# Moving one cached row from the differential stage to the last stage

## The edit

The third row of the differential stage becomes the first of two rows in the last stage. The three slots in which the samples' output is made move back by two or three, and the load of the last rows' results waits for both of them.

```diff
 DIFF_PLAN = [
     (spread(0, [2, 2, 1, 2, 1, 2, 1, 2, 1, 2]), 9, spread(14, [1, 0, 1, 1, 1, 1, 1, 1, 1])),
     (spread(23, [2, 1, 2, 1, 2, 1, 2, 1, 0, 1, 2, 1]), 34, spread(39, [1] * 8)),
-    (spread(48, [1, 2, 1, 2, 1, 2, 1, 2, 1, 2, 1]), 58, spread(63, [1, 1, 2, 2, 1, 1])),
 ]
...
-AT_WEIGHTS = 51
-AT_OUTPUT = 53
-AT_GATE = 57
-OUT_ROWS = Rows(7, 4, [(spread(2, [1, 0, 1] * 8), 25, spread(31, [1, 0] * 8))], OUT_SLOTS, [])
+AT_WEIGHTS = 54
+AT_OUTPUT = 56
+AT_GATE = 59
+OUT_PLAN = [
+    (spread(0, [1] * 16), 15, spread(20, [1, 0] * 8)),
+    (spread(16, [1, 1, 1, 0] * 5 + [1]), 36, spread(41, [1] * 8)),
+]
+OUT_ROWS = Rows(6, 4, OUT_PLAN, OUT_SLOTS, [])
...
-                if q == R.own[0] + 3:
+                if q == R.own[-1] + 3:
                     at = slice(R.first, NS)
-                    sp.wait_ge(R.row_stored, 32)
+                    sp.wait_ge(R.row_stored, 32 * R.count)
```

## The computation

```python
past_k = cache_k[l][page_table].reshape(DEC_BATCH, past, H_DIFF, 2, DH_DIFF)
past_v = cache_v[l][page_table].reshape(DEC_BATCH, past, H_DIFF, DV_DIFF)
k_all = jnp.concatenate([past_k, dk], axis=1)
v_all = jnp.concatenate([past_v, dv], axis=1)
# diff_attend, for every sample:
s = jnp.einsum('bqhcd,bkhcd->bhcqk', q, k) * (DH_DIFF ** -0.5)
p = jax.nn.softmax(s, axis=-1)
a = p[:, :, 0] - lam * p[:, :, 1]
return jnp.einsum('bhqk,bkhe->bqhe', a, v)
```

## Where the time went without the edit

| what | value |
|---|---|
| time, median of 3 runs | 1746.12 us (1745.63 to 1750.31) |
| the profiled execution, its time | 1756.91 us |
| its span | 1755.1 us |
| busy: TensorE, VectorE, ScalarE, GpSimd | 89%, 57%, 37%, 56% |
| last block's work of the differential stage ends on TensorE | 1476.9 us |
| first transpose of the last stage | 1488.7 us |
| TensorE busy, 1150 to 1250 us | 97.75 of 100 us |
| TensorE busy, 1250 to 1350 us | 90.01 of 100 us |
| TensorE busy, 1400 to 1477 us | 54.90 of 77 us |
| TensorE busy, 1477 to 1532 us | 31.99 of 55 us |
| TensorE busy, 1532 to 1606 us (DMA share 0.60, 202 GB/s) | 74.00 of 74 us |
| TensorE busy, 1606 to 1630 us | 17.80 of 24 us |
| TensorE busy, 1630 to 1690 us (DMA share 0.61, 210 GB/s) | 60.00 of 60 us |
| TensorE's waits in the last stage | 22.4 us for the loads of u, 4.3 us and 1.9 us for VectorE's steps of the row |

### Its profile

One profiled execution on the slowest core, in us unless ns is written; L12 is line 12 of the kernel. 1 busy time (PEld: TensorE's weight loads), 2 busy tenths in 40 slices (PEclk: granted clock), 3 DMA queues, 4 the chain that ended last, 5 costly groups with the idle time before them and its releaser, 6 DMA issues. The chain is left out here.

```text
span 1755.1 us, 29261 instructions
## 1 busy us (share of the span) xinstructions
PE 1566.2 (89%) x8692; PEld 1194.9 (68%) x8692; DVE 999.0 (57%) x1829; ACT 651.8 (37%) x1818; POOL 978.7 (56%) x1924
## 2 busy tenths in 40 slices
PE   4899988898889869899999999999988975799999
PEld 3677766665657547777768787777876753566676
DVE  3476865765754436666456674456676563566123
ACT  5343322321323214465545655456544662000010
POOL 3477775775754268755387875646787453531000
PEclk8999999998999889999999999999999997899999
DMA  6474666686585567534476543754465153557541
GB/s 216 139 244 152 204 225 223 209 285 225 165 262 193 193 219 246 204 115 144 158 239 217 181 157 118 261 166 147 169 210 173 39 170 101 174 189 243 191 169 62
DMA packets 190622, 324.46 MB, mean 185 GB/s; under 512 B 19881, under 2 KB 86834, under 8 KB 182266
## 3 DMA queue, kind: packets, MB, share of 16 engines
q1 hardware_dynamic: 137122, 199.30, 35.1%
q10 hardware_dynamic: 50272, 114.87, 18.9%
q0 software_dynamic: 3072, 8.43, 1.3%
HBM read 277.99 MB, written 44.53 MB: 184 GB/s over the span
## 5 line engine op out<-in xcount | busy, mean ns | idle before, releaser
L316 POOL TENSOR_TENSOR s_ring<-s_ring,s_q_row 128x1024 f32<-128x1024 f32 x128 | 306.0, 2402 | 176.5 <-DMA s_ring<-in_cache_k 118.6
L1704 PE MATMUL s_z<-g_w_hi,g_h_tile 128*128 128x512 f32 x512 | 222.5, 435 | 21.8 <-DVE s_row L1663 11.0
L1121 PE MATMUL s_z<-g_w_hi,s_h_hi 128*128 128x512 f32 x512 | 223.6, 437 | 14.5 <-DVE g_w_lo L1004 14.5
L1444 ACT ACTIVATE s_p<-s_sc,s_neg_max 128x1024 f32<-128x1024 f32 (+4 forms) x192 | 167.7, 877 | 131.6 <-DVE s_neg_max L1628 102.9
L1122 PE MATMUL s_z<-g_w_lo,s_h_hi 128*128 128x512 f32 x512 | 205.1, 401 | 0.0
L1123 PE MATMUL s_z<-g_w_hi,s_h_lo 128*128 128x512 f32 x512 | 205.0, 400 | 0.0
L1706 PE MATMUL s_z<-g_w_hi,g_h_tile 128*128 128x512 f32 x512 | 202.8, 396 | 0.0
L1705 PE MATMUL s_z<-g_w_lo,g_h_tile 128*128 128x512 f32 x512 | 202.2, 395 | 0.0
L1753 PE MATMUL s_o<-s_v,s_aT 128*128 128x128 f32 x1088 | 154.3, 283 | 4.5 <-ACT s_aT L1425 4.5
L323 DVE TENSOR_REDUCE s_scores<-s_ring 128x16 f32<-128x1024 f32 x128 | 152.6, 1211 | 6.1 <-POOL s_ring L316 5.0
L780 ACT COPY s_v<-s_z 128x128 f32<-128x128 f32 x64 | 17.0, 265 | 350.6 <-PE s_z L1123 337.5
(11 more groups left out here) (262 smaller groups left out, 3340.3 us busy)
## 6 DMA issues: line engine op xcount, KB each, us to landing
s_ring<-in_cache_k SPq DMA_DIRECT2D x256, 256.0 KB, 3.4
s_ring<-in_cache_v SPq DMA_DIRECT2D x256, 256.0 KB, 3.2
g_h_tile<-h_split_scratch ACTq DMA_DIRECT2D x64, 1024.0 KB, 5.4
s_ring<-in_w_in SPq DMA_DIRECT2D x64, 256.0 KB, 3.6
s_w_raw<-in_w_in ACTq DMA_DIRECT2D x36, 256.0 KB, 4.8
s_table<-c_rope_ret ACTq DMA_DIRECT2D x64, 128.0 KB, 3.9
u_scratch<-s_gate POOLq DMA_DIRECT2D x32, 256.0 KB, 4.0
h_split_scratch<-s_h_hi ACTq DMA_DIRECT2D x32, 256.0 KB, 3.3
```

The source lines that it names most:

```text
L316: pool.tensor_tensor(slot[:], slot[:], bc(R.q_row[r % 2][:].unsqueeze(1), [P, 2, 512]), ALU.mult).then_inc(R.keys_times_q, 1)
L1121: pe.matmul(b[:], hi[:, c, :], g.w_hi[:, wc, :], start=(wc == 0), stop=False)
L1444: act.activation(dst, score_bank[e % 2][:, 0:w], ACT.Exp, bias=neg_max[a % 2][:, m:m + 1], scale=-1.0, accum_out=sums[a % 2][:, m, u:u + 1 ...
L1704: pe.matmul(z_bank[:], hi, g.w_hi[:, c, :], start=(c == 0), stop=False)
```

## On the chip

Slower: a run takes 5.6% more time than it did.

The changed kernel takes 1846.45 us (median of 4 runs, 1837.61 to 1848.25) beside 1746.21 us before: a ratio of 1.0562, 95% interval 1.0539 to 1.0586. Forecast were 1752 us and at most 1767 us.

What follows compares the result with a forecast made beforehand. TensorE was taken to bound both stages; about -16 us in the differential stage and +22 us in the last stage gave +6 us: 1752 us, range 1736 to 1767, chances 0.3 faster, 0.24 same, 0.46 slower.

Steps and rivals of the forecast that it cites:

- The differential stage, -16 us: Stage losing the row: value matmuls 8.2 us, row steps 1.5, wait at a combine 5, drain perhaps 1; together about -16 us.
- Late output of the samples, 5 us of waiting: Last stage: output would end near 1736.4, but TensorE wants it for transposes whose split began at 1731.9: 5 us of waiting.
- Late values, 5 us: Last stage, slots 20 to 35: two rows' keys and values load beside u, x, y through a ring of four: +5 us.
- Two shorter waits at the rows' steps, -2 us: Last stage: the long wait at the row's end, 4.3 us, becomes two shorter ones: -2 us.
- The lower clock, 2 us: Last stage: TensorE runs at the lower clock behind its wait for the samples' late output: 2 us more.
- The opening, 2 us: Last stage's opening slots: row sums now run where u's load queues behind a ring slot a VectorE sum must free: +2 us.
- the last row's new slots, nothing: Last stage: the prediction had no term of its own for the last row's new slots.

## Review

### Why the prediction was wrong

**The main cause.** The moved row itself costs 90 us in the last stage: with it left out, and all else as changed, the kernel took 1756.0 us in place of 1846.5 us. In the profiles of these two kernels TensorE's idle time in the last stage differs by 59.9 us: 38.3 us are waits for the moved row's values, 17.2 us waits at small steps of its softmax and output, 4.2 us waits for u. TensorE's busy time differs by 32.4 us, of which 15.8 us are the same output products at a lower clock (272.0 against 256.2 us), and the row's own matmuls, 8.4 us at the full clock for its values, are most of the rest.

The waits for values come from loads that stand in line. The last stage issues its cached pages, u and x from one queue in program order, and its ring has four places. Where the moved row's values and the last row's keys are loaded in turn, a value load stands behind a key load whose place VectorE frees too late, and five times TensorE waits 6.4 to 8.6 us: 45.1 us for the values of both rows, none before. With only the order within a slot turned round, values ahead of keys, the waits fell to 14.5 us and the kernel took 1820.4 us. With a ring of eight and a queue that goes five pairs ahead, the ring's loads in the same order, they fell to 3.9 us and it took 1800.7 us, 46 us less than the changed kernel. A further 18 us are the rows' softmax steps, in which TensorE and VectorE wait for one another: taken a slot later on TensorE, on top of the ring of eight, they brought the time from 1800.7 to 1782.4 us. A part of these 46 and 18 us belongs to the last row, which without the moved row still waits 6.8 us for values and 9.9 us at steps. The last 26 us (1782.4 - 1756.0) were not tested further; the row's own matmuls, the lower clock behind the waits that remain, and VectorE's late start of the samples' own retention (a wait of 10.3 us in that kernel) are in them.

The Trainium skill's page "DMA: Bandwidth & Descriptors", section "Anatomy of one DMA — SWDGE (gpsimd) path", says that the DMA engines don't wait on semaphores: a wait happens on the issuing sequencer, ahead of the dispatch. The trace agrees, though the loads here are issued by SyncE and not by GpSimd: the load queue stood 109.3 us in waits for key sums in the last stage, 59.5 us before the change, and everything behind stood with it.

**The differential stage, -16 us: about right, its exact size not shown.** The prediction took off 9.7 us for the row's own matmuls, 5 us for TensorE's wait behind a slow combine (VectorE's step that joins the two softmax maps), and 1 us for the end of the stage. The stage became 15.9 us shorter in the two profiles (859.5 to 843.6 us), TensorE's busy time in it 9.0 us (787.4 to 778.4). The combine fell from 5.8 to 0.8 us; TensorE had waited 3.4 us for it, not 5. But the profiled execution of before was 10.7 us above its median, and in the profiles of six variants of the changed kernel, whose differential stage is the same code, the stage took 846 to 850 us. An estimate from the times: they differ by 100.2 us and the last stages by 112.6 us, which leaves some 12 us.

**Late output of the samples, 5 us of waiting: right.** The prediction let the output begin behind VectorE's addition and added up its steps; it did begin there, and TensorE waited 5.1 us for it. (The steps as given add up to 1736.3 us and not 1736.4, which changes nothing.)

**Late values, 5 us: the step that failed.** The prediction saw that a ring of four must feed keys and values of two rows at once, beside u, x and y, and put 5 us on it without following the order of the loads. Measured: 45.1 us of waits. The bytes as such were not the limit: over the stretch of the waits the DMA engines' share was 0.60, as in a stretch of the kernel before in which TensorE did not wait, and the same bytes in another order left 14.5 us of waits. The prediction had the rule at hand, since it named it for the opening slots (a load of u behind a ring place that a VectorE sum must free), and didn't apply it to values behind keys. Nor was it the cost of issuing: with page numbers that needn't be read the kernel took 1836.8 us, 10 us less.

**Two shorter waits at the rows' steps, -2 us: wrong in sign, the second failure.** The prediction took the 4.3 us that TensorE waits for the row's maximum to become two shorter waits. They were 8.3 and 3.2 us, and TensorE's waits at all steps of the rows went from 7.0 us (4.3, 1.9 and 0.8) to 27.1 us. In the differential stage before the change the same steps cost TensorE almost nothing (0.8 us of waits from 1040 to 1476 us); a slot there is some 12 us long. A slot of the last stage holds about 3 us of products.

**The lower clock, 2 us: too little.** The prediction had it behind the late output alone. Behind each of the five long waits for values the granted clock was 0.50 to 0.54, nearly all at the 1.2 GHz level, for the next 3.7 us. The output products, the same 768 matmuls, were busy for 272.0 us after and 252.3 us before; the value matmuls of two rows 22.7 us, against 8.4 us for one. That is some 26 us more than the work itself (19.7 and 5.9). The Trainium skill's page "TensorE: Matmul & The Clock Gate", section "HAM oscillation — how this bites in real kernels", describes a loop whose every round begins at the lower clock because a DMA wait came before it; the trace agrees, with 0.50 to 0.54 behind the long waits and a mean of 0.84 for the stage.

**The opening, 2 us, and the last row's new slots, nothing: too little.** The prediction gave 2 us to loads of u that queue behind the moved row's keys; the waits for u grew from 22.4 to 29.9 us, those behind the first tile from 10.6 to 15.2 us. Without the moved row the last stage still took 290.3 us against 270.0 us before; the prediction had 7 us for all of that (the late output with its clock).

### What to carry to other kernels

Work that fits into idle time of one stage needn't fit into that of another with the same idle share: ask how long a slot is, how many dependent hops between engines the work takes, and whether a slot hides a hop. Where loads of several consumers share one in-order queue and ring, write the order down, and ask of each load which consumer must have finished before it can be issued; a ring counted in bytes says nothing of that. And a longer ring is not enough when the queue fills it before it comes to its other loads: with a ring of eight alone, the waits for u grew from 29.9 to 55.7 us.

### What the runs showed of the hardware that was not expected

- Loads issued sooner did not arrive sooner, in the round that was read. With page numbers that needn't be read, and so 2.9 us from a key load to the last of two value pairs instead of 5.5 us, the values came 5.5 us after the last issue instead of 2.6 us.
- A combine of 128x512 on VectorE took 5.82 us (1299.11 to 1304.93) while two of the moved row's key products ran on GpSimd (1299.69 to 1304.37), and 0.752 us in the changed kernel without them. Of the other combines from 1250 to 1350 us only that of 128x384 ran beside a key product (1288.96 to 1291.36): it took 2.06 us (1289.71 to 1291.77), and 0.62 us in the changed kernel. Both ended 0.4 to 0.6 us behind the products. It looks as if VectorE waited for GpSimd's instruction to end; no run tested that.
